# Attention kernel: where a projection block's two halves stand among four key tiles

## What was changed

The first half of a block stays after the products of the first of its four tiles. The second half moves from the second tile to the third, and the copies from VectorE's third quarter to the fourth. The projections' sizes, banks and waits are as they were.

```diff
@@ attn_pe
             products(T)
             h, b, q = blk_at(T)
-            if q < 2 and (h or b >= UPF):
-                project(e, h, b, 4 * q, 4 * q + 4)
+            if q % 2 == 0 and (h or b >= UPF):
+                project(e, h, b, 2 * q, 2 * q + 4)
@@ attn_dve
             if hm is not None:
                 gather(hm, 2)
             h, b, q = blk_at(g)
-            if q == 2 and (h or b >= UPF):
+            if q == 3 and (h or b >= UPF):
                 drain(e, h, b)
             if hm is not None:
                 close1(hm)
```

## The computation

```python
h = rms_norm(x, norm_mix_g[l])
proj = h @ w_in[l]                     # q, k, v of every head among its columns
...
s = einsum('bhmqd,bhmkd->bhmqk', qb, k) + bias      # m: two maps per head
s = where(causal, s, -inf)
p = softmax(s, axis=-1)
a = p[:, :, 0] - lam_full * p[:, :, 1]
o = einsum('bhqk,bhkd->bhqd', a, vf)
```

## Where the time went without the edit

| | |
|---|---|
| median, lowest, highest of the timed runs | 1937.28, 1935.77, 2167.53 us |
| profiled execution: its own time; span of its slowest core | 1939.07 us; 1938.0 us |
| spans of the eight cores | 1929.0 to 1938.0 us |
| TensorE busy (matmul) | 1860.5 us, 96% |
| VectorE busy | 850.2 us, 44% |
| ScalarE busy | 1004.9 us, 52% |
| share of the chain that ended last | PE 92%, DMA 3%, DVE 2%, issue 2%, ACT 1% |
| granted TensorE clock, 40 slices | 0.9 or more in all but one early one (0.7) |

### One profiled run, no edit

How to read it: one execution, slowest core, us unless ns; L and a number is a source line. 1 busy time by engine, 2 the same in 40 slices (tenths; PEclk the granted TensorE clock), 3 DMA queues, 4 the chain that set the end, 5 groups by cost and what they waited for, 6 DMA issues and landing times.

```text
span 1938.0 us, 43612 instructions; the slowest of 8 cores (1929.0 to 1938.0 us)
## 1 busy us (share of the span) xinstructions
PE 1860.5 (96%) x15074; PEld 1167.9 (60%) x15074; DVE 850.2 (44%) x1614; ACT 1004.9 (52%) x1631; POOL 447.3 (23%) x734
## 2 busy tenths in 40 slices
PE   3699999999999999999999999999999999999998
PEld 2578778867676767777676767444444444444443
DVE  5867767754444444443535352311135030312216
ACT  5677667657676766767666768211124303021134
POOL 2246665620000000000000000222211605143240
PEclk9799999999999999999999999999999999999999
DMA  9722531210101010100001010321269522222004
GB/s 244 204 42 33 84 60 30 49 34 6 22 8 24 8 21 10 21 10 15 16 5 27 5 24 13 68 44 30 36 158 190 90 41 44 44 44 44 1 12 163
DMA packets 103666, 98.00 MB, mean 51 GB/s; under 512 B 75080, under 2 KB 75848, under 8 KB 103328
## 3 DMA queue, kind: packets, MB, share of 16 engines
q0 software_dynamic: 22672, 41.78, 13.2%
q1 hardware_dynamic: 80784, 53.44, 10.6%
HBM read 112.04 MB, written 8.39 MB: 62 GB/s over the span
## 4 chain that ended last, share of the span: by engine, by line
PE 92%; DMA 3%; DVE 2%; issue 2%; ACT 1%; SPq 0%; POOL 0%; DVEq 0%; ACTq 0%; POOLq 0%
PE psum L1029 13%; PE psum L1051 13%; PE psum L1266 11%; PE psum L1423 11%; PE psum L1411 11%; PE psum L669 6%; PE psum L672 6%; PE psum L791 5%; PE psum L483 4%; PE psum L1337 3%; PE psum L674 3%; PE psum L808 2%; DMA big<-xl 2%; DMA big<-big 1%; PE psum L1032 1%
## 5 line engine op out<-in xcount | busy, mean ns | idle before, releaser
L1084 ACT ACTIVATE big<-psum 128x1024 bf16<-128x1024 f32 (+3 forms) x640 | 558.0, 894 | 233.3 <-PE psum L1029 147.2
L1051 PEld LDWEIGHTS psum<-big 128*128 128x128 bf16 x4352 | 292.8, 98 | 110.3 <-issue 1.5
L1029 PE MATMUL psum<-big 128*128 128x512 bf16 (+3 forms) x1280 | 346.9, 347 | 6.0 <-ACT big L1084 2.4
L1051 PE MATMUL psum<-big 128*128 128x129 bf16 x4352 | 350.2, 220 | 0.3 <-ACT big L1084 0.3
L1434 ACT ACTIVATE big<-psum 128x512 f32<-128x512 f32 x128 | 76.4, 597 | 308.6 <-PE psum L1411 305.8
L1460 DVE TENSOR_TENSOR big<-psum,big 128x512 f32<-128x512 f32 x128 | 88.4, 690 | 335.0 <-PE psum L1423 335.0
L1266 PE MATMUL psum<-big 128*128 128x512 bf16 x1024 | 222.1, 379 | 0.0
L1411 PE MATMUL psum<-big 128*128 128x512 bf16 x1024 | 221.7, 379 | 0.0
L1423 PE MATMUL psum<-big 128*128 128x512 bf16 x1024 | 221.7, 379 | 0.0
L1386 POOL TENSOR_TENSOR big<-big 128x512 bf16<-128x512 f32 x128 | 133.6, 1044 | 194.3 <-ACT big L1434 194.3
L1423 PEld LDWEIGHTS psum<-big 128*128 128x128 bf16 x1024 | 100.2, 98 | 120.8
(11 more groups left out here) (141 smaller groups left out, 2171.6 us busy)
## 6 DMA issues: line engine op xcount, KB each, us to landing
big<-xl SPq DMA_DIRECT2D x48, 512.0 KB, 9.8
big<-w POOLq DMA_DIRECT2D x8, 2048.0 KB, 14.8
big<-w_blk POOLq DMA_DIRECT2D x48, 256.0 KB, 4.6
out<-big SPq DMA_DIRECT2D x16, 512.0 KB, 2.6
big<-w_vo POOLq DMA_DIRECT2D x8, 512.0 KB, 11.7
big<-w_am POOLq DMA_DIRECT2D x16, 256.0 KB, 6.3
big<-big SPq DMA_TRANSPOSE x172, 2.4
big<-vb SPq DMA_DIRECT2D x5, 512.0 KB, 8.2
```

Source lines behind the costliest of these rows:

```text
L1029: ins = e.matmul(bk[:, c0:512], lhsT=KTx[:, i * 128:(i + 1) * 128], rhs=QTx[:, m * 512 + c0:(m + 1) * 512], start=True, stop=True)
L1051: ins = e.matmul(oreg(a, u), lhsT=Pb[T % 3][:, a, u * 128:(u + 1) * 128], rhs=Vg[:, i, 0:129], start=(i == 0 and (u == 0 or (u == 3 and a ...
L1084: t_e.on(e.activation(out=Pb[T % 3][:, :, c0:512], in_=psum[:, 2 * (T % 2):2 * (T % 2) + 2, c0:512], func=AF.Exp, scale=0.125))
```

## Measured

The edit hardly moved the run time (+0.45%).

The changed kernel is slower by half a per cent: the ratio to the kernel before is 1.0045, 95% interval 1.0029 to 1.0061, some 9 us of 1938. Two of its six runs took 1947.42 and 1948.67 us; the median of the six, 2057.02 us, is not comparable, as the other four ran with one die at a lower granted clock, a state that strikes any kernel.

A forecast was written before the change was run, and what follows sets the result against it. Attention was taken as bound by TensorE, busy nearly throughout. Narrow diagonal ends +10 us, wide ends +9 us and value blocks -5 us gave net +14 us: 1951 us, range 1930 to 1964.

The forecast's parts named there:

- Two bare tiles in a row lose 0.15 us to the exponentials, and the new order saves it.: Attention's full tiles: the wait on ScalarE should vanish; 39 value blocks gain 0.13 us each, -5 us.
- The other end that the forecast named: If signalling and copies hide better in the gap, about 150 blocks gain 0.15 us each: 1916 us; no separate chance.
- In full tiles a key or query block swaps that wait for one of the same size.: TensorE can restart after 1.9 us, two tiles give 1.76 us: one 0.15 us wait replaces another.
- At the wide half of a diagonal 0.4 us more.: 23 key or query blocks end there; by scaling 1.4 us of work, 0.4 us more each, 9 us.
- At the narrow end 0.7 us more, from 0.3 to 1.0 us of waiting.: About 15 key or query blocks end in a diagonal's narrow half, 0.9 us of work: 15 x 0.7 = 10 us.
- 38 key and query blocks each pay for themselves.: Diagonal losses summed block by block: about 15 at the narrow half, 10 us, and 23 at the wide half, 9 us.

## Review

### Why the prediction came out near, and which of its terms were off

The kernel became 0.45% slower, about 9 us, all of it in attention. Below, a block is one of the 20 pieces of a head's q, k and v projection, named by kind and number; its time is that from its first half to the next block's. A bare tile has no projection half, and the closing is VectorE's arithmetic on the finished sums of a group of 512 queries. Short copies means that the second of the two copies of a key or query block was cut from 512 to 16 columns.

The main cause is that the projection has one PSUM bank: in the new order only two tiles of scores and products stand between the end of a block and the start of the next, where three stood, and a key or query block's two copies on VectorE, 0.68 and 0.69 us, with the signalling around them, hold that bank for 1.89 us. That was the gap after 11 of the 12 types of key and query block in the kernel after, and after two of them before. With the second copy cut to 16 columns the new order took 0.992 of the kernel before instead of 1.0045; the same cut in the old order gained only 0.36%. With three of the twenty blocks of a head (q2, k4, k6) put back to the old places the ratio was 0.9983. The prediction said 14 us slower, by this mechanism; direction and mechanism held, and the size was too large. That it came as near as 5 us is in part luck: of what it left out, 7.2 us gained at v2 and 6.1 us lost at k3 nearly cancel.

- *Two bare tiles in a row lose 0.15 us to the exponentials, and the new order saves it.* Held. The value blocks in full tiles went from 5.47 to 5.32 us, four types together -4.6 us; -5 us was forecast. The forecast counted 39 blocks at 0.13 us; the traces show 30, at 0.15 us each. The other end that the forecast named, each of some 150 blocks gaining 0.15 us, did not come: besides v2, 45 intervals of six types gained.
- *In full tiles a key or query block swaps that wait for one of the same size.* Held for k0, q0 and k5 (5.41 to 5.39, 5.42 to 5.46, 5.41 to 5.38 us). With short copies in the new order they fell to 5.27, 5.28 and 5.27: the gain was there, and the copies ate it. k1 and q3, which the forecast left out, did gain 0.13 us each, 2.0 us in all. In their gap stand the scores of a first diagonal tile, with the mask's matmuls on top; this work takes as long as the copies, as with short copies both stayed within 0.01 us of their time.
- *At the wide half of a diagonal 0.4 us more.* Held: q2, k2 and k6 +0.40, +0.48 and +0.40 us. With short copies their gap was 1.45 us, against 1.4 us of work in the forecast.
- *At the narrow end 0.7 us more, from 0.3 to 1.0 us of waiting.* Too large: k4 and q1 lost 0.45 us. The new wait was sized well: by start times it is 0.9 us after q1, 0.74 us of it in the list of waits. The old one was mis-sized: the gap was 1.89 us in the old order as well, so the old order already waited for its copies there, beyond the 0.3 us that I put down to the exponentials; shorter copies in the old order took q1 from 4.19 to 4.02 us and k4 from 4.17 to 3.92 us. What the move cost is the work of one narrow tile taken out of a gap of fixed length.
- *38 key and query blocks each pay for themselves.* This step failed. q1 and k2 paid 6.5 us, and v2 right after them gave back 7.2: in each of the heads 1 to 7 (of 0 to 7) the stretch q1 + k2 + v2 took 14.01 us before and 13.91 after. VectorE sets its length. It works almost without a break from q1's copies through k2's and the closing of a group to v2's copy, which TensorE waits for (7.4 us of waits before, 2.2 after). k2's longer wait lies inside that run and costs nothing. q1's copies began 0.45 us later after q1's start, but the run from them to v2's copy shrank from 10.53 to 9.98 us, as closing steps now fill 0.51 us in which VectorE waited for k2's second half. With only the value blocks spaced, v2 stayed at 5.05 us, so its gain came from the blocks ahead; with the copies put back ahead of the closing steps, the run took 11.48 us and v2 5.44 us.
- *Left out: what stands ahead of the copies in VectorE's program.* At k3 a closing step of 0.69 us now came before them, and 6.1 us were lost. With that step put behind the copies, k3 fell from 5.83 to 5.11 us and the ratio from 1.0045 to 1.0007.

The bottom line by blocks: -6.6 us from blocks that lose no bare pair any more (v0, v3, v5, v7, k1, q3), +10.0 at q2, k4, k6, +6.1 at k3, -0.7 for q1, k2, v2 together, -0.2 for the rest: +8.6 us. The two largest errors pull apart: the losses at q1 and k2 were counted as if they stayed, and k3's was not counted. What is left of the forecast's excess is mostly the narrow end, 10 us forecast and 6.7 measured, and the 2.0 us of k1 and q3.

Two notes of the Trainium skill bear on this. "VectorE: DVE Perf Modes", section "The TRN2 errata", gives a VectorE operation out of PSUM 120 cycles, plus its elements per partition divided by the multiplier of its mode, at 0.96 GHz; with a multiplier of one, an estimate from this page is 0.66 us for 512 columns and 0.14 us for 16. The trace shows 0.68 to 0.69 and 0.18 us, a little more. The trace also shows the same time for 64 partitions as for 128, which is why the two copies of a key block cost twice the one of a value block. "Perfetto Trace Analysis", section "Identifying the Most-Contended Engine", says that matmul busy share is no good measure of how close TensorE is to its limit. This case agrees: TensorE read 96% busy before, while waits of 0.15 us between bare tiles, in no list of waits, were worth 4.6 us at four block types.

### What to carry to other kernels

When work is spread to hide one engine's latency, look at the shared buffer it passes through: moving the end of a block later takes time from the gap in which its bank must be emptied, and the gap must hold copies plus signalling also where the tiles are shortest. Sum such waits stretch by stretch, not block by block: where a second engine runs without a break and sets the pace, a wait of the first engine costs only what it adds to that run, and work moved into an idle moment of the run shortens it. When a copy moves in an in-order program, check what now stands ahead of it and what it will hold up while it waits.

### What the runs showed of the hardware that was not expected

Cutting a copy from 512 to 16 columns left 0.18 us of its 0.69 us. Copies of 64 and of 128 partitions by 512 columns took the same 0.68 to 0.69 us.

The list of waits misses much of what start times show: in the kernel after, the wait of 0.12 us ahead of k1 in full tiles (1008.58, where the products' work ends at the pace of the tiles around it, to 1008.70) carries no idle mark at all, as the modelled end of the matmul before it reaches past it.
